# Sampled attention: the next sequence's keys transposed and copied ahead of this one's exponential, and the two halves joined on TensorE

### What does this kernel compute?

```python
s = jnp.einsum('bchgd,bchkrd->bchgkr', qc, kg) * SCALE
mask = vc_[..., None] & (kpos <= pc[None, :, None, None, None])
prob = _masked_softmax(s.reshape(B, C, NSA_KV_HEADS, Q_PER_KV, -1),
                       mask.reshape(B, C, NSA_KV_HEADS, 1, -1)).reshape(s.shape)
return jnp.einsum('bchgkr,bchkrd->bchgd', prob.astype(vg.dtype), vg)
...
o_win = _win_sample(q, kw_all, vw_all, pos, k_pos)
g = jax.nn.sigmoid(g_nsa.reshape(B, T, NSA_HEADS, 3))
o = g[..., 0:1] * o_cmp + g[..., 1:2] * o_slc + g[..., 2:3] * o_win
```

### What does the change do?

In step b TensorE transposes quarter 0 of sequence b+1 after quarter 3's scores, and quarter 1 after quarter 4's scores. ScalarE copies both ahead of the exponential of b, VectorE copies the other half's quarter 0 ahead of the last addition, and its other quarters as before. The transposes of sequence b-1's probabilities come one quarter later and the products with its values follow them; VectorE's two copies of probabilities stand at quarters 2 and 4 in place of 1 and 3, ScalarE's at 1, 3 and after the loop. The last two sequences are written out of the hardware loop. At the end of the phase the weights are formed on all 128 rows, spread over a (128 x 64) pattern in one VectorE instruction of 128 x 1024, and 48 matmuls in the program (for each of 8 sequences: slc, win and the compressed part, for each of 2 groups) weigh, add and transpose at once. Two small copies and one addition for this stand at the start of VectorE's phase, and one clearing of the unused rows of osum in the phase ahead.

```diff
--- before.py
+++ after.py
@@ -1482,6 +1482,7 @@
             copy = dve.tensor_copy
             tt = dve.tensor_tensor
 
+            link.put(dve.memset(osum[MR:P], 0.0))
             link(dve.memset(qbd[:], 0.0))
             for j in range(NG):
                 for gg in range(NKV):
@@ -1627,6 +1628,8 @@
         nmax = sb("nmax", [P, NB, 2])
         sums = sb("sums", [P, NB, 2])
         o_all = sb("o_all", [P, NB, 2, DH])
+        w, other, den, gates = (sb(n, [P, NB, 2]) for n in ("w", "other", "den", "gates"))
+        stacked = sb("stacked", [P, MR])
         t_ps = [pb(f"t{k}", [P, 512]) for k in range(2)]
         s_ps = [pb(f"s{k}", [P, 512]) for k in range(2)]
         p_ps = [pb(f"p{k}", [P, 4, P]) for k in range(2)]
@@ -1642,7 +1645,7 @@
         pt_set = [sem("pt_set0"), sem("pt_set1")]
         assert FT * TOK <= 2 * SCOLS
         gelu = Gelu(nc, sem, r["yT"], s_at)
-        weighed, w_set, dup_set, oT_done, oT_set, ch_v, ch_p = (sem(n) for n in ("weighed", "w_set", "dup_set", "oT_done", "oT_set", "ch_v", "ch_p"))
+        weighed, w_exp, w_set, oT_done, oT_set, ch_v, ch_p = (sem(n) for n in ("weighed", "w_exp", "w_set", "oT_done", "oT_set", "ch_v", "ch_p"))
         block = ctx.enter_context(nc.Block())
         first = lambda b: isinstance(b, int) and b == 0
         second = lambda b: isinstance(b, int) and b == 1
@@ -1656,9 +1659,11 @@
 
             step(0, 0, 0)
             step(1, 1, 0)
-            with eng.Fori(1, NB // 2) as i:
+            with eng.Fori(1, NB // 2 - 1) as i:
                 for k in range(2):
                     step(2 * i + k, k, i)
+            for k in range(2):
+                step(NB - 2 + k, k, NB // 2 - 1)
             step(NB, 0, NB // 2)
 
         per_b = (NQ, KQ)
@@ -1803,27 +1808,40 @@
 
             def step(b, k, turn):
                 before = (b - 1, 1 - k, turn - (1 if k == 0 else 0))
-                if not end(b):
-                    transposes(b, k, turn, 0)
-                    transposes(b, k, turn, 1)
+                after = (b + 1, 1 - k, turn + (1 if k == 1 else 0))
+                ahead = not end(b) and not (isinstance(b, int) and b == NB - 1)
                 for q in range(NQ):
                     if not end(b):
                         scores(b, k, q)
                         if q + 2 < NQ:
                             transposes(b, k, turn, q + 2)
-                        if q == NQ - 1:
+                        elif q == NQ - 2 and ahead:
+                            transposes(*after, 0)
+                        elif q == NQ - 1:
                             new_scores(b, k)
-                    if not first(b):
-                        prob_transposes(before[0], before[1], q)
-                        if q:
-                            values(*before, q - 1)
+                    if not first(b) and q >= 1:
+                        prob_transposes(before[0], before[1], q - 1)
+                    if q == NQ - 1 and ahead:
+                        transposes(*after, 1)
+                    if not first(b) and q >= 2:
+                        values(*before, q - 2)
                 if not first(b):
+                    prob_transposes(before[0], before[1], NQ - 1)
+                    values(*before, NQ - 2)
                     values(*before, NQ - 1)
 
+            transposes(0, 0, 0, 0)
+            transposes(0, 0, 0, 1)
             sequences(pe, step)
-            pe.wait_ge(dup_set, 1)
+            pe.wait_ge(w_set, 1)
+            weights = s_all[0][:, 0:2 * NB * MR].rearrange("p (b n m) -> p b n m", b=NB, n=2)
             for b in range(NB):
-                ins = pe.transpose(t_ps[0][:, b * MR:(b + 1) * MR], s_all[0][0:MR, b * P:(b + 1) * P], ident[0:MR, 0:MR])
+                for n in range(3):
+                    for g in range(NKV):
+                        m = slice(g * MR // 2, (g + 1) * MR // 2)
+                        ins = pe.matmul(t_ps[0][g * DH:(g + 1) * DH, b * MR // 2:(b + 1) * MR // 2],
+                                        o_all[:, b, n, :] if n < 2 else osum[:, b, :],
+                                        weights[:, b, n, m] if n < 2 else stacked[:, m], start=(n == 0), stop=(n == 2))
             ins.then_inc(oT_done, 1)
 
         def take_keys(eng, copy, b, i, q):
@@ -1851,15 +1869,20 @@
             copy = lambda out, in_: act.activation(out, in_, ACT.Copy)
             gelu.scalar(act)
 
+            take_keys(act, copy, 0, 0, 0)
+            take_keys(act, copy, 0, 0, 1)
+
             def step(b, k, turn):
-                if not end(b):
-                    take_keys(act, copy, b, 0, 0)
-                    take_keys(act, copy, b, 0, 1)
+                ahead = not end(b) and not (isinstance(b, int) and b == NB - 1)
                 for q in range(NQ):
                     if not end(b) and q + 2 < NQ:
                         take_keys(act, copy, b, 0, q + 2)
-                    if not first(b) and q % 2 == 0:
-                        take_probs(act, copy, b - 1, q)
+                    if not first(b) and q % 2 == 1:
+                        take_probs(act, copy, b - 1, q - 1)
+                    if ahead and q + 2 >= NQ:
+                        take_keys(act, copy, b + 1, 0, q + 2 - NQ)
+                if not first(b):
+                    take_probs(act, copy, b - 1, NQ - 1)
                 if not end(b):
                     act.wait_ge(max_set, b + 1)
                     col = lambda t, n: row(t[:, ds(b, 1), n:n + 1])
@@ -1869,7 +1892,7 @@
 
             sequences(act, step)
             act.wait_ge(weighed, 1)
-            act.activation(s_all[1][0:MR, 0:32], s_all[1][0:MR, 0:32], ACT.Exp).then_inc(w_set, 1)
+            act.activation(w[:], w[:], ACT.Exp).then_inc(w_exp, 1)
 
         @block.vector
         def _(dve):
@@ -1878,6 +1901,9 @@
             tt = dve.tensor_tensor
             link(copy(qs[0][:], qbd[:, 0, :]))
             dve.sem_inc(q_set, 1)
+            link(tt(stacked[:], ident[:, 0:MR], ident[:, MR:P], ALU.add))
+            for h in range(2):
+                link(copy(gates[half(h)], g_rows[:, :, 1:3]))
             gelu.vector(dve, link)
             dve.wait_ge(gelu.done, FT)
             dve.wait_ge(m_ld, 32)
@@ -1901,16 +1927,19 @@
                 link(copy(o_all[:, ds(b, 1), :, :].rearrange("p b n c -> p (b n) c"), o_ps[:]))
                 dve.sem_inc(o_set, 1)
 
+            take_keys(dve, copy, 0, 1, 0)
+
             def step(b, k, turn):
-                if not end(b):
-                    take_keys(dve, copy, b, 1, 0)
+                ahead = not end(b) and not (isinstance(b, int) and b == NB - 1)
                 for q in range(NQ):
                     if not end(b):
                         add(b, k, q)
                         if q + 1 < KQ:
                             take_keys(dve, copy, b, 1, q + 1)
-                    if not first(b) and q % 2:
-                        take_probs(dve, copy, b - 1, q)
+                        elif q == KQ - 1 and ahead:
+                            take_keys(dve, copy, b + 1, 1, 0)
+                    if not first(b) and q in (2, 4):
+                        take_probs(dve, copy, b - 1, q - 1)
                 if not end(b):
                     dve.wait_ge(new_done, b + 1)
                     for n, at in enumerate((NEW_S, NEW_W)):
@@ -1928,47 +1957,32 @@
                 link.restart()
 
             sequences(dve, step)
-            n16 = NB * 2
-            high = s_all[1][0:MR, 64:64 + n16 * DH]
-            terms = s_all[0][0:MR, 0:n16 * DH]
-            w = s_all[1][0:MR, 0:32].rearrange("p (h b n) -> p h b n", h=2, b=NB)
-            t = s_all[1][0:MR, 32:64].rearrange("p (h b n) -> p h b n", h=2, b=NB)
             dve.wait_ge(exp_done, NB)
             dve.wait_ge(pt_done, NQ * NB)
-            link.put(copy(w[:, 0], nmax[half(0)]))
-            link.put(copy(w[:, 1], nmax[half(1)]))
-            link.put(copy(t[:, 1], sums[half(1)]))
-            link(copy(high, o_all[half(1)].rearrange("p b n c -> p (b n c)")))
-            link(tt(t[:, 0], w[:, 0], w[:, 1], ALU.min))
-            link.put(tt(w[:, 0], t[:, 0], w[:, 0], ALU.subtract))
-            link(tt(w[:, 1], t[:, 0], w[:, 1], ALU.subtract))
+
+            def swapped(dst, src):
+                for h in range(2):
+                    link.put(copy(dst[half(h)], src[half(1 - h)]))
+                link.sync()
+
+            swapped(other, nmax)
+            link(tt(other[:], other[:], nmax[:], ALU.min))
+            link(tt(w[:], other[:], nmax[:], ALU.subtract))
             dve.sem_inc(weighed, 1)
-            dve.wait_ge(w_set, 1)
-            link.put(tt(t[:, 0], w[:, 0], sums[half(0)], ALU.mult))
-            link(tt(t[:, 1], w[:, 1], t[:, 1], ALU.mult))
-            link(tt(t[:, 0], t[:, 0], t[:, 1], ALU.add))
-            link(dve.tensor_scalar(t[:, 0], t[:, 0], 1e-30, None, ALU.max))
-            link(dve.reciprocal(t[:, 0], t[:, 0]))
-            link(tt(t[:, 0], t[:, 0], g_rows[:, :, 1:3], ALU.mult))
```

(33 more changed lines are left out.)

### What does the profiler show before the change?

The page is one execution under the profiler, slowest core; times in us unless marked ns, Lnnn a source line. Parts: engine busy times, 40 slices in busy tenths (PEclk is TensorE's granted clock), DMA queues, the critical chain, the costliest instruction groups (busy, mean ns, idle before and its releaser), DMA issues. The chain is left out here.

```text
span 2785.5 us, 37959 instructions
## 1 busy us (share of the span) xinstructions
PE 2454.4 (88%) x14067; PEld 1915.3 (69%) x14067; DVE 1176.9 (42%) x2241; ACT 797.8 (29%) x1624; POOL 175.8 (6%) x250
## 2 busy tenths in 40 slices
PE   4995886999976768999987999989799998999998
PEld 2553664454444436777765888834799998999998
DVE  1452862455554446667643111112321222555554
ACT  1211141444442224444422110001211112444442
POOL 0000321111011100000000000000000000000000
PEclk9997886999988888999898999999899999999999
DMA  5003004323214420000001111032211111212122
GB/s 193 19 0 90 1 2 140 106 92 104 83 63 186 196 110 7 1 2 0 1 16 46 46 46 45 0 121 64 66 57 45 43 40 62 71 38 79 38 78 72
DMA packets 122370, 171.93 MB, mean 62 GB/s; under 512 B 19792, under 2 KB 101424, under 8 KB 113744
## 3 DMA queue, kind: packets, MB, share of 16 engines
q1 hardware_dynamic: 102992, 80.07, 10.0%
q0 software_dynamic: 13952, 85.47, 8.3%
q10 hardware_dynamic: 5312, 4.96, 0.5%
HBM read 155.91 MB, written 18.70 MB: 63 GB/s over the span
## 5 line engine op out<-in xcount | busy, mean ns | idle before, releaser
L1311 PE MATMUL c_h_ps<-c_xT,c_w 128*128 128x510 f32 (+1 forms) x576 | 256.1, 569 | 11.6 <-ACT c_xT L1407 7.5
L2818 DVE TENSOR_TENSOR f_a_lo<-aT,f_a_hi 128x1088 fp32r<-128x1088 f32 x128 | 164.4, 1290 | 117.6 <-ACT f_a_hi L2780 116.7
L2757 PE MATMUL f_ps<-f_a_hi,f_w_hi 128*128 128x384 f32 (+1 forms) x768 | 173.1, 333 | 18.0 <-DVE f_a_lo L2818 10.9
L2780 ACT ACTIVATE f_a_hi<-aT 128x1088 fp32r<-128x1088 f32 x128 | 141.4, 1109 | 137.9 <-PE f_ps L2757 137.9
L2604 PE MATMUL e_ps<-e_h_hi,e_w_hi 128*128 128x384 f32 (+1 forms) x768 | 170.4, 330 | 10.9 <-DVE e_h_lo L2651 10.9
L2757 PE MATMUL f_ps<-f_a_hi,f_w_lo 128*128 128x384 f32 (+1 forms) x768 | 171.1, 331 | 0.0
L2757 PE MATMUL f_ps<-f_a_lo,f_w_hi 128*128 128x384 f32 (+1 forms) x768 | 170.9, 330 | 0.0
L2604 PE MATMUL e_ps<-e_h_lo,e_w_hi 128*128 128x384 f32 (+1 forms) x768 | 170.1, 329 | 0.0
L2604 PE MATMUL e_ps<-e_h_hi,e_w_lo 128*128 128x384 f32 (+1 forms) x768 | 170.1, 329 | 0.0
L2177 ACT ACTIVATE pr_prob<-pr_s_ps,pr_nmax 128x63 f32<-128x63 f32 (+6 forms) x192 | 109.7, 571 | 192.7 <-DVE pr_nmax L2210 183.5
L2641 DVE TENSOR_TENSOR e_w_lo<-aT,e_w_hi 128x1024 fp32r<-128x1024 f32 x32 | 39.2, 1225 | 295.6 <-ACT e_w_hi L2614 295.6
(11 more groups left out here) (440 smaller groups left out, 4156.9 us busy)
## 6 DMA issues: line engine op xcount, KB each, us to landing
aT<-in_w_ffn SPq DMA_DIRECT2D x32, 512.0 KB, 4.1
f_w<-in_w_ffn SPq DMA_DIRECT2D x32, 512.0 KB, 3.5
m_w_g<-in_w_in SPq DMA_DIRECT2D x16, 512.0 KB, 5.1
w_qkv<-in_w_in SPq DMA_DIRECT2D x8, 652.0 KB, 19.2
scratch_x<-o_x POOLq DMA_DIRECT2D x9, 512.0 KB, 4.8
hT<-scratch_x POOLq DMA_DIRECT2D x4, 1152.0 KB, 7.0
xt<-in_x_prompt SPq DMA_DIRECT2D x8, 512.0 KB, 3.7
o_x<-in_x_prompt SPq DMA_DIRECT2D x8, 512.0 KB, 4.1
```

What stands on the lines that cost most here:

```text
L1311: ins = pe.matmul(out, w1[:, v, c, :], xT[v][:, c % (LP // 2), :, c // (LP // 2):c // (LP // 2) + m], start=(c == 0), stop=(c == LP - 1))
L2757: ins = pe.matmul(ps[f][:, b, 0:cols], w[m % 2][wp][:, k, f * P:(f + 1) * P], a[n % AB][ap][:, at:at + cols], start=(n == 0 and e == 0), s ...
L2780: copy = lambda out, in_: act.activation(out, in_, ACT.Copy)
L2818: dve.tensor_tensor(a_lo[n % AB][:], aT[:, KC * c + k, :], a_hi[n % AB][:].bitcast(F32), ALU.subtract).then_inc(a_split, 1)
```

### What were the times without the change?

| | us |
|---|---|
| time, median of 3 runs | 2780.34 |
| the three runs | 2777.86 to 2786.72 |
| the profiled execution's own time | 2787.05 |
| its span | 2785.5 |
| TensorE busy in the span | 2454.4 (88%) |
| VectorE busy | 1176.9 (42%) |
| ScalarE busy | 797.8 (29%) |
| 925 to 950 us: TensorE, VectorE, ScalarE busy | 18.28, 11.49, 7.43 |
| 925 to 950 us: granted clock, DMA share | 0.86, 0.48 |

### Did it help?

Change in run time: -0.29%.

| | before | changed |
|---|---|---|
| median of 15 runs | 2781.05 us | 2770.88 us |
| range | 2771.99 to 2786.72 us | 2764.91 to 2780.74 us |
| span of the profiled run | 2785.5 us | 2769.2 us |
| ratio | | 0.9971, 95% interval 0.9959 to 0.9983 |

The changed kernel is faster by 0.29%, some 8 us by the ratio (the medians lie 10.2 us apart). The prediction had it at 2757 us, between 2747 and 2770. The forecast direction came in, with about a third of the forecast size.

The account below looks back on a forecast made before the run. No engine was full; it took the handover waits as the bound, with a gather loop of 21 us beside a 20.2 us period. Handovers (22 to 28 us) and end (2 us), less set-up, gave about 25 us: 2757 us, range 2747 to 2770.

Parts of the forecast that it names:

- seven handovers: Between sequences: first scores start once queries are ready, not up to 4.8 us later; 3.2 to 4 us each, 22 to 28 us.
- the end of the phase: After the last sequence, 11.9 us: wide VectorE instructions become one, small matmuls come in; 2 us less.
- this second loop: Gathers' release to next release: DMA busy 14 us, keys wanted at quarter 3, then 7 us; closes at 21 us.
- the other loop: Query copy to next query copy: 24.2 us before, some 4 us saved, so a period of 20.2 us.
- The second term: In the loop through the gathers, from keys wanted at quarter 3 to the next release: estimated 7 us.
- The first: In the loop through the gathers, DMA engines kept busy after release, about 926 to 940: 14 us.
- The handover: Between two sequences: scores no longer wait for ScalarE's key copy; up to 4.8 us gone, some 4 us net.
- VectorE's part: At the phase's end: its wide instructions become one, about 6 us less.
- the wait for TensorE: At the phase's end: some 4 us of small matmuls at low clock come in.
- The danger named: Quarter 3: TensorE waits for gathers, its clock falls every step; about one more microsecond a sequence, 2788 us; slower 0.03.

### Why was the prediction wrong?

The prediction summed to 25 us of gain, of them 22 to 28 us from seven handovers of 3.2 to 4 us each and 2 us from the end of the phase, and gave 2757 us. The measured gain is 0.29%, about 8 us by the ratio and 10.2 us by the medians (2770.88 us against 2781.05 us).

**The main cause.** The change moves the wait from the handover between two sequences to quarter 3 of each sequence. The next sequence's keys are asked for there some 10 us earlier than before, and they have not arrived. TensorE now waits 13.2 us in all for key gathers, where before it had waited for none between two sequences, and works at half clock for a while behind several of these waits. GpSimd issues the keys of the next sequence only behind the values of this one, and these are held until a late product with the values of two sequences before has freed their buffer. With nothing changed but GpSimd's order, keys ahead of values, the changed kernel took 2748.98 us, 1.24% less than the kernel before, without one wait for keys. In a second set of runs it took 2751.83 us, 20.4 us less than the changed kernel on the same chip (2772.22 us); the five intervals that had waited for keys fell from 117.4 to 95.9 us. In the kernel before, the same reordering left the phase at 231.3 us (231.0 before).

**The step that failed is the size of this second loop.** The prediction saw it, and put it at 14 us from the release of the gathers to the keys' arrival and 7 us from there to the next release: 21 us, just over the 20.2 us of the other loop (queries, scores, maximum). It was 23.4 us on average over the five intervals that it rules. The second term was right, 7.2 us. The first was 16.1 us. It had been read off the coarse bars of DMA activity, 926 to 940 us, and that is not the time between release and use. Even in the kernel before, the release was at 925.42, and the last gather of keys, issued at 932.31, landed 8.3 us later, at 940.6: 15.2 us, and over five turns of that kernel 14.7 to 16.1 us. In the changed kernel the last gather landed 8.0 to 9.8 us after its issue, 9.2 us on average, against 7.8 to 9.2 us and 8.4 us in the kernel before. These 2.4 us, five times, are 12 us of the missing gain: 117.4 us for the five intervals where 21 us each would have been 105 us. Another 2.7 us were never there: the forecast took 24.2 us for each of the seven old intervals, and they average 23.8 us.

**The handover was right.** Forecast was that the next sequence's first scores start as soon as its queries are there, worth some 4 us each time. The first scores start 0.3 us after the query copy instead of 5.0 us and at full clock. Of the two intervals that the gathers don't rule, the last fell from 23.6 to 17.9 us, more than the 4 us that were forecast. The first fell from 23.5 to 18.8 us in one trace, but it was 22.8 us in three other traces with the new loop, where TensorE worked through it at a low clock: 0.72 granted in one of them, 1.00 in the trace with 18.8 us. With keys ahead of values the other five came to 18.8 to 19.5 us, so the 20.2 us forecast for a period without waits for keys were a little too long.

**The end was near enough.** Forecast were 2 us, measured 1.4 us (11.9 to 10.5 us); the new end alone, put into the kernel before, left the total unchanged, ratio 1.0003 (0.9990 to 1.0016). VectorE's part fell by some 5 us (forecast 6) and the wait for TensorE grew by about 4 us (forecast 4).

**The danger named was the right place, with the wrong outcome.** The prediction's strongest way to a slower kernel was that TensorE waits at quarter 3 for gathers and its clock falls. The wait comes in five of the seven intervals, and the clock falls behind it in four of them; but it takes back most of the gain and no more, as the loop through the gathers, 23.4 us, is still shorter than the 23.9 us that these five took before.

**The rest.** The phase shrank by 12.7 us in one pair of traces and by 10.9 us in another trace of the changed kernel, and the ratios of two sets of runs, 0.9971 (0.9959 to 0.9983) and 0.9966 (0.9947 to 0.9985), allow 11 us. The 16.3 us between the two spans at first compared hold 7.2 us from ahead of the phase, less 5 us behind it, which the change doesn't account for: a second trace of the changed kernel reached the phase 5.9 us later than the first, and two runs of the kernel with keys ahead of values differed by 10.4 us in the latter stretch.

The gap between activity and arrival can be seen in the changed kernel's DMA view of 892 to 912 us (40 slices of 0.5 us):

```profile
DMA  0000000499899889998999989989995100000000
GB/s 0 0 0 0 0 0 33 111 414 295 311 442 442 344 352 414 492 459 365 459 393 410 492 360 442 475 360 475 393 442 246 49 0 33 16 0 0 0 0 0
```

By the bars the engines are busy from 895.5 to 908 us, while the release was at 893.34 and the last keys count as landed at 910.0 (issued at 900.20, landing 9.8 us later), 2.0 us behind the last busy slice. But the GB/s row shows bytes until 909.5: the gathers' queue still moves three packets of some 8 KB each, at 908.6, 908.9 and 909.2, too little for the bars of 16 engines to show. So 0.8 us pass from the last of these to the landing; in the kernel before the last such bytes went at 940.0 and the landing was at 940.6. Such late packets stand in four of the changed kernel's five turns, and the one without them had the shortest landing, 8.0 us; why they come late stays open. The Trainium skill, page "DMA: Bandwidth & Descriptors", section "Anatomy of one DMA — SWDGE (gpsimd) path", has a fixed cost of about 2 us for each transfer, most of it between the last byte and the semaphore. These two instances show less behind the last byte, 0.8 and 0.6 us.

The Trainium skill, page "Perfetto Trace Analysis", section "DMA Instruction — SWDGE (GPSIMD)", says that such an instruction's end is the end of writing descriptors, not of moving data. The traces agree: each gather's row on GpSimd takes 0.96 us, and in the changed kernel the keys' data landed 7.5 to 9.8 us after issue.

### What carries over to other kernels?

When work is moved ahead of a wait, its inputs are asked for earlier too: follow each back to the instruction that releases its transfer, and sum release to release around the loop by rows (release, queue ahead of it, issue to landing, use, next release), not by the bars of DMA activity. A forecast whose two loops are 20 and 21 us has no margin, and an error of 2 us in the longer one falls into every turn. Where a queue issues in fixed order, put first what is asked for first and whose buffer is free first; here this took 20.4 us off the changed kernel, more than the change itself had brought, and nothing off the phase in the kernel before, where the keys were there in time.

### What did the runs show of the hardware that was not expected?

With keys ahead of values, one and the same kernel took 438.8 us in one run and 449.2 us in another for a stretch of the prompt phase, with the same instructions and a granted clock of 0.92 and 0.89; a single pair of traces can't place differences of that size.

One and the same interval of the changed kernel took 18.8 us in one trace and 22.8 us in another. In both, TensorE waited 2.44 us at its start and then had the same work, with a granted clock of 1.00 in one and 0.72 in the other.

The fourth of four gathers in a row (half a cache's keys for a sequence) landed 7.8 to 9.2 us after its issue in five turns of the kernel before, and 8.0 to 9.8 us in five turns of the changed one. The longest landings go with a few packets of 8 KB that follow some 0.3 us apart behind the rest, where the bars of DMA activity already read zero.
